# Reordering the gain multiplications around a sum of squares, and moving one setup copy from GpSimd to VectorE

**Profile.** One profiled execution on the slowest core, in us unless ns is written; L12 is line 12 of the kernel. 1 busy time (PEld: TensorE's weight loads), 2 busy tenths in 40 slices (PEclk: granted clock), 3 DMA queues, 4 the chain that ended last, 5 costly groups with the idle time before them and its releaser, 6 DMA issues.

```text
span 3793.1 us, 44414 instructions
## 1 busy us (share of the span) xinstructions
PE 3632.9 (96%) x15584; PEld 2830.4 (75%) x15584; DVE 1837.1 (48%) x2238; ACT 1008.0 (27%) x1326; POOL 1407.9 (37%) x583
## 2 busy tenths in 40 slices
PE   8999999999998999999999999898899999889997
PEld 7888766788887888865778887665688876467886
DVE  6441326664325543234765423667463554748163
ACT  3222223222222222223322222233221223322111
POOL 4444332344443444422334443321254432124442
PEclk9999999999999999999999999898999998899998
DMA  4323221233332332321223322210233321113331
GB/s 135 100 94 111 78 64 54 77 95 95 100 99 74 105 94 100 106 67 50 67 81 102 98 96 88 71 40 23 61 105 94 100 83 37 37 45 91 98 94 67
DMA packets 475270, 310.75 MB, mean 82 GB/s; under 512 B 17084, under 2 KB 433951, under 8 KB 475135
## 3 DMA queue, kind: packets, MB, share of 16 engines
q1 hardware_dynamic: 473568, 306.75, 26.8%
q10 hardware_dynamic: 1567, 2.18, 0.2%
HBM read 305.22 MB, written 3.67 MB: 81 GB/s over the span
## 4 chain that ended last, share of the span: by engine, by line
issue 64%; POOL 25%; PE 9%; POOLq 1%; DVE 0%; DMA 0%; ACT 0%; DVEq 0%; ACTq 0%
POOL wl L454 25%; PE bank L472 2%; PE bank L476 2%; PE bank L477 2%; PE bank L495 1%; PE bank L491 1%; PE bank L497 1%; POOLq L453 0%; POOLq L451 0%; PE bank L498 0%; DVE y_sb L2051 0%; DMA onehot<-in_onehot_dram 0%; DVE var L1489 0%; DVE var L1468 0%; DVE out_tok L2057 0%
## 5 line engine op out<-in xcount | busy, mean ns | idle before, releaser
L454 POOL TENSOR_TENSOR wl<-raw,wh 128x1024 fp32r<-128x1024 f32 x576 | 1407.1, 2445 | 2332.5 <-ACT wh L1129 2331.7
L1129 ACT ACTIVATE wh<-raw 128x1024 fp32r<-128x1024 f32 x576 | 607.4, 1056 | 1615.1 <-PE bank L491 805.5
L491 PE MATMUL bank<-xh,wh 128*128 128x512 f32 x2528 | 996.5, 394 | 3.4 <-DVE xl L1462 3.4
L495 PE MATMUL bank<-xl,wh 128*128 128x512 f32 x2528 | 991.6, 392 | 0.0
L497 PE MATMUL bank<-xh,wl 128*128 128x512 f32 x2212 | 868.2, 393 | 0.0
L491 PEld LDWEIGHTS bank<-xh,wh 128*128 128x128 f32 x2528 | 479.4, 190 | 118.5 <-issue 17.3
L495 PEld LDWEIGHTS bank<-xl,wh 128*128 128x128 f32 x2528 | 479.1, 190 | 99.6
L497 PEld LDWEIGHTS bank<-xh,wl 128*128 128x128 f32 x2212 | 419.5, 190 | 89.2
L472 PE MATMUL bank<-hh,wh 128*128 128x512 f32 (+1 forms) x1216 | 473.0, 389 | 0.0
L476 PE MATMUL bank<-hl,wh 128*128 128x512 f32 (+1 forms) x1216 | 473.0, 389 | 0.0
L477 PE MATMUL bank<-hh,wl 128*128 128x512 f32 (+1 forms) x1216 | 473.0, 389 | 0.0
(11 more groups left out here) (357 smaller groups left out, 3523.9 us busy)
## 6 DMA issues: line engine op xcount, KB each, us to landing
raw<-in_ffn_wi_dram SPq DMA_DIRECT2D x176, 512.0 KB, 3.6
raw<-in_mlp_w_dram SPq DMA_DIRECT2D x128, 512.0 KB, 3.7
raw<-in_w_in_dram SPq DMA_DIRECT2D x102, 512.0 KB, 3.5
raw<-in_ffn_wo_dram SPq DMA_DIRECT2D x88, 512.0 KB, 3.5
raw<-in_w_out_dram SPq DMA_DIRECT2D x32, 512.0 KB, 3.7
raw<-in_w_ple_gate_dram SPq DMA_DIRECT2D x16, 512.0 KB, 3.3
raw<-in_w_a_dram SPq DMA_DIRECT2D x8, 512.0 KB, 3.3
raw<-in_w_b_dram SPq DMA_DIRECT2D x8, 512.0 KB, 3.3
```

The source lines that it names most:

```text
L454: gp.tensor_tensor(wl[j][:], raw[j % RAW_SLOTS][:], wh[j][:].bitcast(F32), ALU.subtract)\
L491: first = pe.matmul(out[0:width, :], h[:, c:c + width], rh[:, k, :], start=k == 0, stop=False)
L495: pe.matmul(out[0:width, :], h[:, c:c + width], rl[:, k, :], start=False, stop=False)
L1129: act.activation(wh[n % SPLIT_SLOTS][:], raw[n % RAW_SLOTS][:], ACT.Copy).then_inc(s.hi_ready, 1)
```

**Timings so far.**

| | before |
|---|---|
| median of 3 runs | 3791.25 us (3790.24 to 3794.86) |
| the profiled execution | 3794.86 us, span 3793.1 us |
| TensorE busy | 3632.9 us, 96% |
| VectorE busy | 1837.1 us, 48% |
| ScalarE busy | 1008.0 us, 27% |
| GpSimd busy | 1407.9 us, 37% |
| mean granted TensorE clock | 0.969 |
| TensorE's waits at L509 for the sum of squares (`acc`) | 12.5 us in 3 waits |
| TensorE's waits at L472 for `xl` of L1482 | 6.0 us in 8 waits |

**Task.**

```python
def rmsnorm(x, g):
    xf = x.astype(jnp.float32)
    y = xf * lax.rsqrt(jnp.mean(xf * xf, axis=-1, keepdims=True) + EPS)
    return (y * g.astype(jnp.float32)).astype(x.dtype)
def swiglu_ffn(x, wi, wo):
    g, u = jnp.split(x @ wi, 2, axis=-1)
    return (jax.nn.silu(g) * u) @ wo
...
        x = x + 0.5 * swiglu_ffn(rmsnorm(x, ffn1_norm[i]), ffn1_wi[i], ffn1_wo[i])
        u = rmsnorm(x, mix_norm[i])
        z = u @ w_in[i]
...
        logits = jnp.where(valid[None, :, None, None], logits + bias, -jnp.inf)   # bias from rel_bias
```

**Patch.** It has two parts. In `norm`, the four gain multiplications of tiles 4 to 7 all stand ahead of the second half of the sum of squares; before, two stood ahead of it and two behind. This concerns the twelve norms that have a gain here; the last norm has none at this place. In the setup, the loads of `rel` and `onehot` go from the second and third place of ScalarE's DMA queue to a place behind all the parameter rows, and `rel_wide` is made by VectorE, ahead of its first gains, instead of by GpSimd; the waits follow.

```diff
         def _(gp):
             gp.memset(ones[:], 1.0).then_inc(s.consts_ready, 1)
-            gp.drain()
-
-            gp.memset(rel[32:33, :], 1.0)
...
-            gp.wait_ge(s.setup_rel, 2 * 16)
-            gp.drain()
-            gp.tensor_copy(rel_wide[:], rel[:, :, None].to_broadcast([33, SW_H, TOEP_REP])).then_inc(s.consts_ready, 1)
...
-            pe.wait_ge(s.consts_ready, 2)
+            pe.wait_ge(s.setup_read, 2)
             pe.wait_ge(s.setup_copied, X_ORDER.index(5) + 1)
             pe.matmul(B5[:, 0:TOEP], rel_wide[:].rearrange("k h r -> k (h r)"), onehot[:], start=True, stop=True)\
               .then_inc(s.rel_psum, 1)
+            pe.wait_ge(s.consts_ready, 1)
...
             act.dma_start(rows1[R_FFN1:R_FFN1 + KT, :, :], a["ffn1_norm"].rearrange("l (r c) -> r l c", c=P))\
                .then_inc(s.setup_first, 16)
-            act.dma_start(rel[0:32, :], a["rel_bias"]).then_inc(s.setup_rel, 16)
-            act.dma_start(onehot[:], a["onehot"]).then_inc(s.setup_rel, 16)
...
             act.dma_start(rows3[:], a["final_norm_g_2"].rearrange("(r c) -> r c", c=P)).then_inc(s.setup_rows, 16)
+            act.dma_start(rel[0:32, :], a["rel_bias"]).then_inc(s.setup_rel, 16)
+            act.dma_start(onehot[:], a["onehot"]).then_inc(s.setup_rel, 16)
...
                 dve.drain().then_inc(s.x_final, 1)
                 if g is not None:
-                    for j in range(4, 6):
+                    for j in range(4, KT):
                         x_times_gain(j, g)
                 sum_half(B, L, k, 1)
-                if g is not None:
-                    for j in range(6, KT):
-                        x_times_gain(j, g)
                 dve.wait_ge(s.ss_psum, norm_no(B, L, k))
                 invert(var[:], B4, 1.0 / D).then_inc(s.inv_var, 1)
...
             dve.tensor_copy(g_first, B7[:, 0:KT]).then_inc(s.setup_read, 1)
+
+            dve.memset(rel[32:33, :], 1.0)
+            dve.wait_ge(s.setup_rel, 2 * 16)
+            dve.drain()
+            dve.tensor_copy(rel_wide[:], rel[:, :, None].to_broadcast([33, SW_H, TOEP_REP])).then_inc(s.setup_read, 1)
             for j in range(4):
                 dve.wait_ge(s.setup_copied, X_ORDER.index(j) + 1)
                 x_times_gain(j, g_first)
```

**Predicted.** TensorE, busy 96% of the span, was taken to bound the kernel; 8.1 us for four exposed norms, 1.5 for the clock and 1.5 for the setup made 11 us more: 3802 us, range 3796 to 3809 us.

**After the run.** New time over old: 1.0079, so slower.

| | before | after |
|---|---|---|
| median, run side by side | 3791.68 us | 3820.51 us (3819.09 to 3828.25) |
| ratio | 1 | 1.0079, 95% interval 1.0061 to 1.0097 |
| span of the profiled execution | 3793.1 us | 3819.1 us |
| TensorE busy | 3632.9 us | 3641.2 us |
| TensorE's waits for the sum of squares | 12.5 us in 3 waits | 29.0 us in 13 waits |

The change makes the kernel 28.8 us slower by the medians (the ratio of the runs is 1.0079), well outside the forecast range of 3796 to 3809 us.

What follows compares the result with a forecast made beforehand.

Steps and rivals of the forecast that it cites:

- the eight norms: The second norm and seven with the same spacing: 2.8 us of slack barely hide the 2.46 us delay, no cost.
- 2.8 us of slack: In the second norm the sum was ready at 396.02 and TensorE came at 398.85, hiding the 2.46 us delay.
- The four exposed norms: The first norm and those at 3082, 1215 and 2388: 2.5, 2.4, 1.8 and 1.4 us more, 8.1 us together.
- The two norms behind the gated embedding: Norms at 1215 and 2388: 0.7 and 1.1 us of slack, so 1.8 and 1.4 us of cost.
- The setup: Before VectorE's first gain: bias loads land near 13.7 us, delaying VectorE by 1 to 2 us, reaching TensorE in full.
- The clock behind fresh waits: Behind three new idle stretches of 1.4 to 2.4 us: matmuls at half clock add 1 to 2 us.
- The counter-case of 3798 us: Bias loads land by 12.4 us and idle stretches spare the clock: about 7 us remain; chance of the same 0.27.

**Why the forecast of 3802 us was wrong.**

The kernel took 3820.51 us, 28.8 us more than before, because with the gains reordered TensorE waits for the sum of squares in every norm (29.0 us in 13 waits, 12.5 us in 3 before). The reordering alone, without the change of the setup, cost 29.8 us: 16.8 us come from the eight norms in which the forecast had no cost, 13.0 us from the four for which it had 8.1.

**Direction and where TensorE is bound: right.** The argument was that TensorE bounds the kernel (96% busy) and that two more gains ahead of a norm's reduction only delay its sum. The kernel became slower, and the earlier xl of tiles 6 and 7 gained hardly anything: TensorE's waits for xl were 6.0 us in 8 waits before, 5.3 us in 5 with the reordering alone and 8.9 us in 8 in the whole change.

**The step that failed: that 2.8 us of slack hide the delay in eight norms.** The delay was taken as two gains at the duration of the rows, 2 x 1.23 = 2.46 us. But the rows were of gains that ran while GpSimd stood still. Where the third gain was put, GpSimd forms the wl of the next slab, for 2.4 us, and in the new place that gain's xl took 2.80 us instead of 0.75 in the second norm, and 2.40 us or more in all eight. The delay in the second norm became 4.5 us, the slack ran out, and TensorE waited 1.55 us or more in each of the eight. That is the main cause of the miss: with the reordering in these eight norms alone the kernel took 3810.83 us, 16.8 us more than before, where the forecast had nothing. The trace before had the instruction at 391.89, inside the reduction that was about to be moved, and the forecast didn't look at GpSimd's row there. It also had the price: 18 of its xl took 2.37 to 2.98 us, each beside a wl of GpSimd, as in the first half of the second norm:

```profile
329.70 2.40 POOL L454 TENSOR_TENSOR wl<-raw,wh 128x1024 fp32r<-128x1024 f32 x1 [3.04 <-ACT wh L1129]
...
329.73 2.92 DVE L1482 SCALAR_TENSOR_TENSOR xl<-x_sb,par,xh 128x512 fp32r<-128x512 f32 x1
```

That GpSimd is the cause, and not the order itself, was shown by holding ScalarE's rounding, and with it GpSimd's wl, until the third gain was done, in six of the eight: the third gain's xl took 0.75 us again, the six waits for the sum were gone, and the eight-norm kernel took 3801.86 us, 9.3 us more than before instead of 16.8. The intervals of these two kernels' ratios overlap a little (up to 1.0039, from 1.0026), so the size of the gain is less sure than that the waits are gone. It isn't the rounding itself: in the kernel before, an xl ran its whole 0.75 us beside one. Held 1.2 us longer, in the whole change, the waits for the sum went as well, but TensorE waited 1.39 to 1.78 us for the slab instead and the kernel took 3826.44 us. With the shorter hold there were 2.29 us in the second norm between the end of the last gain (393.35) and TensorE's need of the wl (395.64), and the wl took 2.41: it just doesn't fit, and TensorE waited 0.19 us.

The Trainium skill, SBUF — State Buffer, section "SBUF: two separate sides", says that VectorE and GpSimd share one pair of ports as an exclusive lock, which a VectorE instruction needs in a 2-port perf mode, or with two SBUF inputs against a GpSimd instruction that reads SBUF, and that of the two the one that starts first has it, while "the other fully blocks". The trace agrees for the gain: xl reads two SBUF tensors; in the second norm after the change GpSimd began at 395.68, 0.15 us ahead of it, and ended at 398.08, and the xl ended 0.55 us behind that (395.83 + 2.80 = 398.63). The reduction, with one SBUF input, ran over GpSimd's wl in 3.86 us before and 3.83 us with the hold; with GpSimd still beside it, it took 3.77 us in the same norm after the change and 3.85 in the one near 1218 us. One SBUF input alone doesn't spare an instruction: in the setup before the change an xh, which reads one SBUF tensor and usually takes 0.48 us, took 2.58 behind a wl of GpSimd.

```profile
14.62 2.78 POOL L454 TENSOR_TENSOR wl<-raw,wh 128x1024 fp32r<-128x1024 f32 x1 [8.47 <-ACT wh L1129]
...
15.10 2.58 DVE L1480 TENSOR_SCALAR xh<-x_sb,small 128x512 fp32r<-128x512 f32 x1
```

What sets the reduction apart from it, no run here shows.

**The four exposed norms: right in kind, too small.** The forecast had 8.1 us, and 1 to 2 us for the clock. The difference of two kernels, reordering in all twelve norms (29.8 us more) and in the eight (16.8), gives 13.0 us for them. With the reordering alone the wait in the first norm grew from 5.00 to 7.08 us and the one near 3082 us from 0.23 to 2.58, about the 2.5 and 2.4 us foreseen. The two norms behind the gated embedding were to have 0.7 and 1.1 us of slack and so to wait 1.8 and 1.4 us; they waited 1.76 and 2.63. The waits explain only part of the 13.0: in the profiles of the two kernels, whose spans differ by 14.2 us, they grew by 9.0 us (25.7 to 34.7), and TensorE was busy 5.2 us longer (3634.9 to 3640.1). How much of the latter is the reordering's, and how much would differ between two profiles of one kernel, was not measured.

The slack behind the gated embedding was not firm: TensorE comes to these norms out of a long wait (8.53 us near 2374 us) at half the clock (1.2 of 2.4 GHz, its matmuls 0.63 us long instead of 0.39), and how long it stays there varies. Before the change, near 2388 us, the stretch from the first matmul to the product with ones read 0.78 of the full clock:

```profile
2374.20:2387.80 13.60, 13.51 (x47) 0.78 0.32 89
```

With the reordering alone the clock rose sooner and TensorE came about 1 us earlier (12.7 us for its 48 matmuls instead of 13.75), to wait longer (window, busy, clock; then the wait):

```profile
2392.80:2406.40 13.60, 11.03 (x45) 0.94 0.34 97
...
2406.46 0.70 PE L509 MATMUL mb<-acc,ones 128*128 128x512 f32 x1 [2.63 <-DVE acc L1492]
```

**The setup: right in the trace, absent from the time.** The forecast had the bias loads land near 13.7 us and VectorE delayed by 1 to 2 us. It waited for them until 13.60, and with the setup change alone the first product with ones came 1.6 us later. But that kernel took 3793.76 us beside 3794.05, ratio 0.9999 (0.9989 to 1.0008). What such a delay near the start is worth at the end is less than the runs resolve; the interval holds the forecast's 1.5 us as well as nothing.

**The clock behind fresh waits: the size came out by luck.** The forecast had 1 to 2 us for three fresh waits in the exposed norms. In the changed kernel none of these three was followed by slow matmuls; a wait of 1.87 us at 2748 us, in one of the eight norms that were to be free, was (about 1.4 us). In the kernel with the reordering alone three waits behind the first norm had such matmuls behind them. Behind one of these, a new wait of 1.96 us, came nine slow matmuls, of which two are shown; their starts lie 0.43 us apart where 0.23 is usual, so they cost about 1.8 us:

```profile
1150.84 1.13 PE L509 MATMUL mb<-acc,ones 128*128 128x512 f32 x2 [1.96 <-DVE acc L1492]
...
1152.88 0.63 PE L472 MATMUL bank<-xh,wh 128*128 128x512 f32 x1
1153.30 0.63 PE L476 MATMUL bank<-xl,wh 128*128 128x512 f32 x1
```

In the changed kernel a wait of 2.56 us was followed by none:

```profile
3102.48 1.12 PE L503 MATMUL mb<-acc,ones 128*128 128x512 f32 x2 [2.56 <-DVE acc L1487]
...
3103.68 0.40 PE L470 MATMUL bank<-xl,wh 128*128 128x512 f32 x1
3103.91 0.40 PE L471 MATMUL bank<-xh,wl 128*128 128x512 f32 x1
```

**The sum, from the traces.** The two spans differ by 26.0 us. At the first norm the product with ones is 3.88 us later, of which 1.6 us are the setup's. In the other eleven norms the waits for the sum grew from 0.23 to 17.9 us (29.0 in all, less 3.83 at the first and 7.26 at the last). That is 3.88 + 17.7 = 21.6 us. Each fresh wait costs about 0.25 us more than its length, since the matmuls around it no longer overlap (in the second norm the time from the start of the last matmul ahead of the product with ones to the start of the first behind it grew from 0.69 to 2.51 us, by 1.82, for a wait of 1.56): some 2.5 us in ten norms. The low clock behind the wait of 1.87 us at 2748 us (seven matmuls) is 1.4 us. Together 25.5 us. That this comes so near to 26.0 is in part chance, since the stretches between the norms differ from profile to profile too: from the product with ones near 3082 us to the next one it was 342.88 us before, and 346.36 us in the kernel with the setup change alone, where no gain was moved. What two mixers gave back and the second block's stretches added was not followed up.

**The counter-case of 3798 us** was to be left without the setup's and the clock's terms, with about 7 us. By the forecast's own terms 8.1 us are left then, 3799 us; the slip of 1 us bears on nothing else.

**What to carry to other kernels.**

The duration of an instruction belongs to its place: before moving a VectorE instruction by some microseconds, read what GpSimd does in the place that it moves to, and whether the instruction that goes there bears it as the one that stood there did. How long the same instruction takes beside GpSimd often stands elsewhere in the same trace. A slack of 2.8 us against a delay of 2.5 us is no slack until the new neighbours are known. And where TensorE arrives out of a long wait, the slack counted from one trace moves with how long its clock stays low.

**What the runs showed of the hardware that was not expected.**

A float32 xl (scalar_tensor_tensor of two SBUF tensors, 128x512) took 2.80 us instead of 0.75 behind a GpSimd instruction that had begun 0.15 us earlier, and ended 0.55 us behind that instruction; a GpSimd wl that began during an xl took 2.7 us instead of 2.4. A float32 xh (tensor_scalar of one SBUF tensor, 128x512) took 2.58 us instead of 0.48 behind such an instruction, while a float32 reduction of 128x2048 ran over a whole one in 3.86 us, against 3.77 to 3.85 with GpSimd still. Waits of TensorE of nearly the same length were followed by nine matmuls at half the clock (1.96 us) or by none (2.56 us).
